# Normalising a head's prompt probabilities: in place by ScalarE with a plain transpose, or by a product with a diagonal of 1/sum

## The diff under test

The four products with the diagonal become four transposes with the identity. VectorE only inverts the sum; ScalarE then scales the probabilities in place, after the second weight split of each head and ahead of the copy of the transposed tile. The buffer of the diagonal goes.

```diff
@@ TensorE, per head
-                        mm = pe.matmul(out[:, t * ROWS:(t + 1) * ROWS], prob[:, h % 2, t * P:(t + 1) * P], inv_sum[:, h % 2],
-                                       start=True, stop=True)
+                        mm = pe.transpose(out[:, t * ROWS:(t + 1) * ROWS], prob[:, h % 2, t * P:(t + 1) * P], ident[0:ROWS, 0:ROWS])
@@ ScalarE
+            def scale_head(h):
+                act.wait_ge(inv_ready, h + 1)
+                act.activation(prob[:, h % 2], prob[:, h % 2], ACT.Copy, scale=col[:, 2 + h % 2:3 + h % 2]).then_inc(prob_ready, 1)
...
+            scale_head(0)
             src = result(act, "oT_dec")
...
                 if h + 1 < NH:
                     head_exponential(h + 1)
                 split_hi(P_MIX + 2 * h + 1 + RING)
+                if h + 1 < NH:
+                    scale_head(h + 1)
                 if h < NH:
                     name = ("probT", h)
@@ VectorE
-            def scale_head(h):
+            def invert_sum(h):
 
                 z = h % 2
                 dve.wait_ge(exp_done, h + 1)
-                dve.reciprocal(col[:, 9:10], col[:, 2 + z:3 + z])
-                dve.drain()
-                dve.tensor_scalar(inv_sum[:, z], ident[0:ROWS, 0:ROWS], col[:, 9:10], None, ALU.mult)
-                dve.drain().then_inc(prob_ready, 1)
+                dve.reciprocal(col[:, 2 + z:3 + z], col[:, 2 + z:3 + z])
+                dve.drain().then_inc(inv_ready, 1)
...
-                    scale_head(0)
+                    invert_sum(0)
...
-                    scale_head(h + 1)
+                    invert_sum(h + 1)
```

More of the change, by code:

```diff
@@ L160, in build @@
         probT = at("probT", [P, 2, 4 * ROWS], h_base, 1024)
-        inv_sum = at("inv_sum", [ROWS, 2, ROWS], h_base, 1584)
         x_res = at("x_res", [ROWS, D], h_base, 0)
@@ L267, in build @@
         dT_ready, pool_hi, pool_ready = sem("dT_ready"), sem("pool_hi"), sem("pool_ready")
-        masked, exp_done, prob_ready, probT_ready = (sem(n) for n in ("masked", "exp_done", "prob_ready", "probT_ready"))
+        masked, exp_done, inv_ready, prob_ready, probT_ready = (sem(n) for n in (
+            "masked", "exp_done", "inv_ready", "prob_ready", "probT_ready"))
         head_hi, head_ready = sem("head_hi"), sem("head_ready")
```

## The program it belongs to

```python
def moba_prompt(q, k, v):          # q, k, v: (1, 8 heads, 512, 128)
    ...
    s_own = jnp.einsum('bhqd,bhkd->bhqk', qc, own_k).astype(jnp.float32) * scale
    s_own = jnp.where(kpos[None, :] <= qpos[:, None], s_own, -jnp.inf)
    ...
    p = jax.nn.softmax(jnp.concatenate([s_sel, s_own], axis=-1), axis=-1)
    ...
    out = jnp.einsum('bhqk,bhqnkd->bhqd', p_sel, vs)
    return out + jnp.einsum('bhqk,bhkd->bhqd', p[..., n_s:].astype(v.dtype), own_v)
```

## Baseline

| | us |
|---|---|
| median of 3 runs | 767.46 (765.94 to 768.21) |
| the profiled execution, its own time | 764.94 |
| its span, slowest core (all cores 756.4 to 763.1) | 763.1 |
| PE busy in the span | 722.3 (95%) |
| DVE busy | 551.0 (72%) |
| ACT busy | 470.9 (62%) |
| read from HBM | 213.43 MB, 281 GB/s over the span |

### One profiled run, no edit

The page is one execution under the profiler, slowest core; times in us unless marked ns, Lnnn a source line. Parts: engine busy times, 40 slices in busy tenths (PEclk is TensorE's granted clock), DMA queues, the critical chain, the costliest instruction groups (busy, mean ns, idle before and its releaser), DMA issues.

```text
span 763.1 us, 10057 instructions; the slowest of 8 cores (756.4 to 763.1 us)
## 1 busy us (share of the span) xinstructions
PE 722.3 (95%) x3604; PEld 473.2 (62%) x3604; DVE 551.0 (72%) x596; ACT 470.9 (62%) x597; POOL 176.0 (23%) x165
## 2 busy tenths in 40 slices
PE   4979999999989999999699999999999999999995
PEld 3657786777657676676355665666656565565653
DVE  4742337633383116788888989899999989899996
ACT  6731227532355113668587787878778777877874
POOL 0002407242021400000013513315050421405040
PEclk9999999999999999999999999999999999999998
DMA  8835536769893999979999999999999999999993
GB/s 262 279 114 161 167 113 200 256 186 328 260 275 118 308 342 315 332 213 340 343 331 320 335 338 318 340 319 343 322 338 339 317 341 314 346 315 340 336 328 100
DMA packets 59288, 215.43 MB, mean 282 GB/s; under 512 B 7069, under 2 KB 7069, under 8 KB 58902
## 3 DMA queue, kind: packets, MB, share of 16 engines
q1 hardware_dynamic: 53704, 194.49, 78.1%
q0 software_dynamic: 5392, 20.29, 8.3%
q10 hardware_dynamic: 144, 0.02, 0.0%
HBM read 213.43 MB, written 1.34 MB: 281 GB/s over the span
## 4 chain that ended last, share of the span: by engine, by line
PE 75%; issue 8%; DMA 5%; DVE 5%; ACT 2%; DVEq 2%; SPq 1%; POOLq 1%; POOL 0%; ACTq 0%
PE ps L515 22%; PE ps L517 22%; PE ps L516 22%; DMA region_a<-xT 3%; DMA h_reg<-pairs 2%; DVE w_lo L1081 2%; PE ps L548 2%; PE ps L606 1%; PE ps L637 1%; PE ps L680 1%; PE ps L748 1%; PE ps L761 1%; PE ps L783 1%; ACT w_hi L829 1%; SPq L475 1%
## 5 line engine op out<-in xcount | busy, mean ns | idle before, releaser
L1081 DVE TENSOR_TENSOR w_lo<-w_raw,w_hi 128x1024 fp32r<-128x1024 f32 x143 | 180.6, 1279 | 146.3 <-ACT w_hi L829 132.8
L829 ACT ACTIVATE w_hi<-w_raw 128x1024 fp32r<-128x1024 f32 x143 | 150.1, 1057 | 151.3 <-PE ps L517 145.6
L515 PE MATMUL ps<-w_hi,hT 128*128 128x512 f32 (+1 forms) x320 | 130.7, 408 | 20.1 <-DVE hT L1103 10.9
L515 PE MATMUL ps<-w_hi,h_hi 128*70 128x512 f32 x352 | 139.6, 397 | 5.4 <-DVE w_lo L1081 5.1
L517 PE MATMUL ps<-w_hi,h_lo 128*70 128x512 f32 x352 | 139.0, 395 | 0.0
L516 PE MATMUL ps<-w_lo,h_hi 128*70 128x512 f32 x352 | 138.6, 394 | 0.0
L517 PE MATMUL ps<-w_hi,hT 128*128 128x512 f32 (+1 forms) x320 | 127.9, 400 | 0.0
L516 PE MATMUL ps<-w_lo,hT 128*128 128x512 f32 (+1 forms) x320 | 127.8, 399 | 0.0
L1081 DVE TENSOR_TENSOR w_lo<-h_reg,w_hi 128x1024 fp32r<-128x1024 f32 x84 | 105.8, 1283 | 11.5 <-ACT w_hi L829 10.1
L829 ACT ACTIVATE w_hi<-h_reg 128x1024 fp32r<-128x1024 f32 x84 | 88.3, 1058 | 20.6 <-PE ps L517 18.8
L515 PEld LDWEIGHTS ps<-w_hi,hT 128*128 128x128 f32 (+1 forms) x320 | 59.1, 185 | 44.9 <-issue 17.6
(11 more groups left out here) (205 smaller groups left out, 869.1 us busy)
## 6 DMA issues: line engine op xcount, KB each, us to landing
w_raw<-pairs SPq DMA_DIRECT2D x143, 512.0 KB
h_reg<-pairs SPq DMA_DIRECT2D x84, 512.0 KB, 17.7
region_a<-pairs SPq DMA_DIRECT2D x64, 512.0 KB, 17.3
region_k<-pairs SPq DMA_DIRECT2D x37, 512.0 KB, 16.4
region_v<-pairs SPq DMA_DIRECT2D x32, 512.0 KB, 17.4
region_a<-xT SPq DMA_DIRECT2D x8, 516.0 KB, 16.3
wp<-w_pool POOLq DMA_DIRECT2D x1, 1024.0 KB, 5.5
cst<-consts SPq DMA_DIRECT2D x1, 807.0 KB, 23.8
```

What stands on the lines that cost most here:

```text
L515: pe.matmul(out, hi, w[0], start=first, stop=False)
L829: act.activation(w_hi[:, s % RING], slot, ACT.Copy).then_inc(hi_ready, 1)
L1081: dve.tensor_tensor(w_lo[:, s % RING], raw(s), w_hi[:, s % RING].bitcast(F32), ALU.subtract).then_inc(lo_ready, 1)
```

## Timing with the edit

Faster: a run takes 0.53% less time than it did.

The kernel after takes 764.14 us (median of 4 runs, 763.67 to 764.8) against 767.39 us for the kernel before in the same session (765.94 to 768.21). The ratio is 0.9947, with a 95% interval of 0.9922 to 0.9971: about 4 us faster by the ratio, 3.25 us by the medians, and clear of 1. In some executions the cores of a die run at a lower clock and the time is some per cent longer; the ratios leave these out, the medians of the experiments do not.

The account below looks back on a forecast made before the run. The prediction took TensorE to set the pace in the prompt heads; a gain of 0.33 us a head, 8 x 0.33 = 2.6 us, gave 764.9 us, range 763.0 to 767.0.

Parts of the forecast that it names:

- The main cause: Eight prompt heads, about 304 to 346 us: TensorE sets the pace, busy 5.00 of 5.00 us, DMA queue share 0.58.
- The price of the block: Each head's probability block on TensorE: eight passes, 1.09 us, become four, 0.50 us, saving up to 0.59 us.
- ScalarE has room for the scaling: Behind each head's weight split: scaling takes 0.6 to 0.72 us, ready at about 329.1 us; TensorE begins at 329.06.
- The danger named: In the heads: scaling waits on a late reciprocal, about 0.8 us a head against 0.59 saved; 769 us; slower, chance 0.07.
- What is kept of it per head: Head loop of about 4.9 us in a 5.3 us period: 0.33 of 0.59 us kept per head, 2.6 us over eight.
- It survives the FFN whole: FFN, TensorE and DMA full: the 2.6 us should survive, as idle DMA share in the heads lets the stream run ahead equally.

## Review

### Why the prediction was nearly right

The forecast was 764.9 us, about 2.6 us faster than 767.46; measured were 764.14 us, and a ratio of 0.9947 (0.9922 to 0.9971). The main cause is the one named: TensorE sets the pace in the head stretch, and each head's block has four passes where the fp32 products had eight. With a plain fp32 product by the identity in place of the transposes, and all else of the change kept, the kernel took 767.63 us against 767.61 before (0.9994, 0.9976 to 1.0012); with the transposes alone, and VectorE's diagonal still made, it took 0.9963 (0.9941 to 0.9984) of the time before. Moving the normalisation to ScalarE brings no gain that the times can show; in the traces the stretch of the eight heads took 37.6 us with it and 38.6 without (mean of the cores).

**The price of the block: right.** The forecast took it from the FFN's plain transposes, 0.50 us for four against 1.09 us for the eight passes, a difference of 0.59 us. The heads' own transposes then showed 0.33 to 0.50 us, in half as many records (32 where there were 64). The Trainium skill, Perfetto Trace Analysis, section Transposes, says to do logical transposes with the transpose operation and not with a standard matmul; this trace agrees, 0.33 to 0.50 against 1.09 us.

**ScalarE has room for the scaling: right but for the last two heads.** It was put at 0.6 to 0.72 us, right behind the weight split and just in time for TensorE. It takes 0.72 us there, and in the middle heads of the profiled core TensorE's weight loads wait 0 to 0.19 us for the scaled tile. At the last two heads they wait 0.54 and 1.11 us, and at the last one the matmuls idle 0.63 us. The danger named, that ScalarE would wait for a late reciprocal and the kernel would take 769 us, did not come: VectorE had inverted the sum before the split ended.

**What is kept of it per head: mis-sized.** The forecast kept 0.33 us of the 0.59, 2.6 us in all, as the loop of split, lower half, mask, exponential and next split was put at 4.9 us. Heads in the middle, at full clock, went from 5.30 and 5.34 us to 4.75 and 4.76, a gain of 0.54 to 0.59 us; the step to the last head grew from 4.46 to 4.74, as its weight loads wait. The stretch of all eight heads went from 41.6 to 37.6 us in the mean of the cores: 4.0 us. About 0.5 us of that is TensorE's clock, as two cores of the kernel before stood at half clock for 10.2 us and none of the kernel after for longer than 6.8; the other six cores gained 3.5 us. The 4.9 us were read at a head with a delay that went with the change, VectorE's lower half behind its diagonal. The split of that head had ended at 328.37 us:

```profile
328.13 0.25 DVE L1237 TENSOR_SCALAR inv_sum<-cst,col 70x70 f32<-70x70 f32 x1
...
328.50 1.23 DVE L1081 TENSOR_TENSOR w_lo<-region_k,w_hi 128x1024 fp32r<-128x1024 f32 x1
```

Two heads earlier, without the delay, ScalarE needed 4.81 us from the start of the split (316.68 us) to where it was ready for the next (321.49), and in the kernel after 4.73 and 4.75 us from split to split. That the loop now sets the pace is read from the trace, not tried: ScalarE goes from the exponential into the next split without waiting for TensorE.

**It survives the FFN whole: wrong.** This is the step that failed. The forecast said that idle DMA share in the head stretch would let the weight stream run ahead by as much as TensorE gains. The stream gained less. The window of the heads in the kernel before, and then in the kernel after (last columns: clock, DMA share, GB/s):

```profile
309.00:344.00 35.00, 35.00 (x202) 24.91 (x201) 27.63 (x48) 22.61 (x41) 0.00 (x0) 1.00 0.85 263
```

```profile
309.00:344.00 35.00, 34.30 (x193) 22.97 (x192) 27.82 (x45) 28.86 (x49) 0.53 (x1) 1.00 0.92 295
```

Idle queues shrank from 0.15 x 35 = 5.2 us to 0.08 x 35 = 2.8 us, so the stream came forward by some 2.4 us on this core (by the bytes, 32 GB/s x 35 us at 330 GB/s, by 3.4), while the core left its heads 4.6 us earlier (the last pass with the values started at 341.1 us in place of 345.7). In the mean of the eight cores the stream had moved some 2.8 us more of transfer by 500 us, and the heads ended 4.0 us earlier. From there to the end the queues are full in both kernels, at 330 GB/s, while TensorE uses pairs faster than that: 450 matmuls in 100 us, less some 20 transposes, make about 72 pairs at six products each, 376 GB/s. The buffers drain, and after 700 us ScalarE waits for pairs on every core, 8.1 us in the mean where it waited 1.1, TensorE idles 2.16 us of 60 on the profiled core, and the time from the heads to the end grew by 1.1 us in the mean and by 3.3 us on the slowest core. With eight FFN pairs loaded only in a quarter of their columns these waits were gone on all cores. The time from the heads to the end then fell by 2.7 us in the kernel after, to 413.0 us (mean of the cores), and by 0.4 us in the kernel before, to 414.2: about 2 us of the heads' gain is lost to the transfers. With the short loads the kernel after took 0.9893 (0.9873 to 0.9912) of the time before and the kernel before 0.9974 (0.9962 to 0.9986), a gap of some 6.2 us against some 4.1 us with all loads. That points the same way, but the intervals leave the difference of 2.1 us uncertain by about 2.6, and part of it is the clock in the heads.

The Trainium skill, HBM Reference, section Specifications (TRN2), puts the share of a core at about 358 GB/s with both cores of a pair streaming; here all eight stream and hold 327 to 334 GB/s in windows of 100 us from 400 to 700 us, which is less, and the measurement decides.

So that the time came out close is partly luck, as errors nearly cancelled. In the mean of the profiled cores 4.0 us were won in the heads, where 2.6 were forecast; some 2.3 us were lost to the transfers at the end, where no loss was forecast; and the time behind the heads was 1.2 us shorter without any waits for pairs, which the forecast did not have and no run explains. That leaves 2.9 us, and the spans fell by 2.8.

### What to carry to other kernels

Where a product with a diagonal both scales and transposes in fp32, price the two apart: here the transpose alone halves TensorE's passes, and the scaling fits on an engine with room. Before counting such a gain, follow the data stream to the end of the kernel: where the consumer already runs faster than the stream and lives on buffers filled ahead, a stage that ends earlier can empty them earlier, and part of the gain is lost again in waits for the last loads (here about 2 of 4 us). To see whether it is, shorten a few loads in both kernels, in all partitions, and compare the stretch behind the change core by core; the whole times also hold what the clock did.

### What was not expected of the hardware

Loads of 256 KB into 64 partitions were not half as dear as loads of 512 KB into 128. Where eight such pairs passed, between 560 and 600 us, the queues stayed full and the cores of the kernel after moved 263 to 329 GB/s, 302 in the mean, in place of some 330. On the worst core nothing was saved by halving the pairs. The same pairs cut to a quarter of their columns in all partitions kept 322 to 333 GB/s on all cores of both kernels.

TensorE's granted clock falls to half (1.2 of 2.4 GHz) between 295 and 302 us on 53 of the 64 profiled cores, and how long it stays there differs from core to core. On cores 1 and 2 of the kernel before it falls while the small decode products run. These are windows of core 1 and then of core 3 in the kernel before, and of core 6 in the kernel after (the clock is the third figure from the end):

```profile
304.00:308.00 4.00, 4.00 (x16) 2.76 (x15) 1.52 (x3) 1.03 (x2) 0.00 (x0) 0.61 1.01 332
```

```profile
304.00:308.00 4.00, 4.00 (x20) 2.33 (x19) 3.29 (x5) 2.26 (x5) 0.00 (x0) 1.00 1.03 371
```

```profile
304.00:308.00 4.00, 4.00 (x19) 2.22 (x18) 2.77 (x6) 1.76 (x3) 0.00 (x0) 0.94 1.05 348
```

Core 1 stood at half clock for 10.2 us and core 3 for 3.4 us; their head stretches took 43.7 and 40.7 us. Over four profiled kernels with fp32 products in the heads (before, the one with ScalarE's scaling, and the two with shortened loads) 13 of 32 cores stood at half clock for 10.2 us; in the four kernels with transposes none stood there for longer than 6.8 us. Part of the mean gain of 4.0 us in the heads is this: the six cores that stood at half clock for 3.4 us or less in the kernel before gained 3.5 us. Each kernel's count is from one execution, and no run tells why the lower clock ends sooner in the kernels with transposes.
